# A two-layer decoder on one core: the last lot of experts without constant matmuls, and layer 0's attention with its queries and values in other slots

## The diff under test

The constant matmuls of the last lot go. In steps 0 to 2 of layer 0's attention the MLA queries of the next pair come right behind the logits, ahead of the transposes; of the sliding-window query halves, one each stands in steps 0, 1 and 3 instead of 0, 1 and 2; the second half of the sliding-window values moves from step 3 to step 4. VectorE and ScalarE read them one step later to match, and the two ring slots are freed a step later. Some semaphores are merged (two signals of the same pair of engines, told apart by their count).

```diff
--- before.py
+++ after.py
@@ -565,7 +565,7 @@
                 return best[:, :, i]
 
             step(dve, V.tensor_reduce(col(0), G, AX.X, ALU.max))
-            V.tensor_tensor(rt[:, 1, :, 0:NG], G, wide(col(0), NG), ALU.subtract).then_inc(sem("glog_ready"), 1)
+            V.tensor_tensor(rt[:, 1, :, 0:NG], G, wide(col(0), NG), ALU.subtract).then_inc(sem("logs_ready"), 1)
 
             def first_max(x_, top, order, n_, tmp, mark):
 
...
@@ -589,7 +589,7 @@
             step(dve, V.tensor_reduce(col(3), rt[:, 4, :, :], AX.X, ALU.max))
             first_max(rt[:, 4, :, :], 3, c("first32"), EXPERTS, rt[:, 5, :, :], rt[:, 7, :, :])
             V.tensor_tensor(mem[:, :, :], rt[:, 6, :, :], rt[:, 7, :, :], ALU.add).then_inc(sem("members"), 1)
-            V.tensor_tensor(st[:, 10:12], col(3), col(2), ALU.subtract).then_inc(sem("gap_ready"), 1)
+            V.tensor_tensor(st[:, 10:12], col(3), col(2), ALU.subtract).then_inc(sem("logs_ready"), 1)
 
 
             def marked(dst, i, values):
...
@@ -782,8 +782,6 @@
                 q.used(ins, g, e)
                 if e == 0 and g == 0:
                     pe_turn_weights(pe, q, it)
-                if g and e < LOT - 1:
-                    keep_warm(6, bank[1])
             pe.wait_ge(B.free[0], upto[q.l][0])
             for e in range(LOT):
                 pe.wait_ge(sem("part_ready"), split_lots(q, g) * LOT + e + 1)
...
@@ -1102,7 +1100,7 @@
                     nc.scalar.activation(u[:, tt, :].rearrange("p (k d) -> p d k", k=KD),
                                          h[:, tt, :].rearrange("p (d k) -> p d k", k=KD), ACT.Copy,
                                          scale=st[:, 4 + tt:5 + tt])\
-                      .then_inc(sem(f"u{tt}_ready"), 1)
+                      .then_inc(sem("tokens_scaled"), 1)
 
             def swa_values(tt):
                 src = B.read(act, ("swv", tt))
...
@@ -1155,7 +1153,7 @@
                     ins.then_inc(sem("exp_ready"), 1)
 
                 for i in range(STEPS[l]):
-                    if l == 0 and i == 4:
+                    if l == 0 and i == 5:
                         swa_values(1)
                     if l == 1 and i in (8, 9):
                         in1_read(act, nc.scalar, i + 2)
...
@@ -1174,11 +1172,11 @@
 
                 ffn_norm(2 * l + 1)
 
-                act.wait_ge(sem("glog_ready"), l + 1)
+                act.wait_ge(sem("logs_ready"), 2 * l + 1)
                 nc.scalar.activation(rt[:, 1, :, 0:GROUPS], rt[:, 1, :, 0:GROUPS], ACT.Exp)\
-                  .then_inc(sem("gexp_ready"), 1)
-                act.wait_ge(sem("gap_ready"), l + 1)
-                nc.scalar.activation(st[:, 12:14], st[:, 10:12], ACT.Exp).then_inc(sem("gapexp_ready"), 1)
+                  .then_inc(sem("powers_ready"), 1)
+                act.wait_ge(sem("logs_ready"), 2 * l + 2)
+                nc.scalar.activation(st[:, 12:14], st[:, 10:12], ACT.Exp).then_inc(sem("powers_ready"), 1)
 
                 act_lots(act, main[l], LOTS * l, range(LOTS - 2))
                 act.wait_ge(sem("rounds_known"), l + 1)
...
@@ -1373,7 +1371,7 @@
                             mla_queries(i)
                         if i == 1:
                             swa_queries(0)
-                        if i == 3:
+                        if i == 4:
                             swa_queries(1)
                         if 8 <= i < 12:
                             into_h("out", i - 8)
...
@@ -1687,6 +1685,8 @@
                     for pair in range(HEADS):
                         if starts(l, pair) == i:
                             logits(pair)
+                    if l == 0 and i < 3:
+                        mla_queries(i + 1)
                     for pair in range(HEADS):
                         if starts(l, pair) + 2 == i:
                             turned_weights(pair)
...
@@ -1694,12 +1694,12 @@
                         if ends(l, pair) == i:
                             weighted(pair)
                     if l == 0:
-                        if i < 3:
-                            mla_queries(i + 1)
-                            swa_queries((i + 1) // 2, (i + 1) % 2)
-                        if i == 2:
+                        if i in (0, 1, 3):
+                            j = min(i + 1, 3)
+                            swa_queries(j // 2, j % 2)
+                        if i == 3:
                             slot_freed(("in", 0, 1))
-                        if i == 3:
+                        if i == 4:
                             swa_values(1)
                             slot_freed(("in", 0, 2))
                         if 7 <= i < 11:
...
@@ -1744,8 +1744,7 @@
                 routed(1, 0)
                 routed(1, 1)
                 keep_warm(10, bank[7])
-                for tt in range(TT):
-                    pe.wait_ge(sem(f"u{tt}_ready"), l + 1)
+                pe.wait_ge(sem("tokens_scaled"), TT * (l + 1))
 
                 pe.wait_ge(sem("members"), l + 1)
                 o = B.begin(pe, ("rank", l))
```

More of the change, by code:

```diff
@@ L604, in route @@
             step(dve, ins)
-            dve.wait_ge(sem("gexp_ready"), l + 1)
+            dve.wait_ge(sem("powers_ready"), 2 * l + 1)
             step(dve, V.tensor_reduce(col(4), rt[:, 1, :, 0:NG], AX.X, ALU.add))
-            dve.wait_ge(sem("gapexp_ready"), l + 1)
+            dve.wait_ge(sem("powers_ready"), 2 * l + 2)
             step(dve, V.scalar_tensor_tensor(out=col(5), in0=st[:, 12:14], scalar=1.0, in1=col(4),
@@ L1073, in mix_norm @@
                         B.release(ins, ("uT", i // 2, "mix", 2 * tt + 1))
-                act.wait_ge(sem("ss_act"), 3 * (i // 2) + 1)
+                act.wait_ge(sem("ss_act"), 4 * (i // 2) + 1)
                 deviations(i)
@@ L1094, in ffn_norm @@
                 squares(i, 1, 1, st[:, 7:8]).then_inc(sem("ss_act"), 1)
-                act.wait_ge(sem("ss_act"), 3 * l + 3)
-                nc.scalar.activation(st[:, 1:2], st[:, 7:8], ACT.Identity, bias=st[:, 1:2]).then_inc(sem("ss_sum"), 1)
-                act.wait_ge(sem("ss_sum"), l + 1)
+                act.wait_ge(sem("ss_act"), 4 * l + 3)
+                nc.scalar.activation(st[:, 1:2], st[:, 7:8], ACT.Identity, bias=st[:, 1:2]).then_inc(sem("ss_act"), 1)
+                act.wait_ge(sem("ss_act"), 4 * l + 4)
                 nc.scalar.activation(st[:, 2:4], st[:, 0:2], ACT.Sqrt, bias=st[:, 8:9],
```

## What the kernel has to compute

```python
for layer in range(2):
    u = rms_norm(h, norm_mix[layer])
    h = h + (even_mixer if layer == 0 else odd_mixer)(u, ...)
    u = rms_norm(h, norm_ffn[layer])
    h = h + hier_moe(u, ...)
return rms_norm(h, norm_final)

def even_mixer(u, ...):        # layer 0: 8 MLA heads and 8 sliding-window heads
    cq, ckv, kr, qs, ks, vs = split(u @ w_in)
    q = rms_norm(cq, g_q) @ w_qb        # MLA queries, from the low-rank cq
    kv = rms_norm(ckv, g_kv) @ w_kvb
    o_a = mla_attention(q_nope, rope(q_rope), k_nope, rope(kr), v)
    o_b = swa_attention(qs, ks, vs, sinks, rel_table)    # window of 128
    return concatenate([o_a, o_b]) @ w_out

def hier_moe(u, ...):          # 4 groups of 8 experts; a token uses 2 experts of its best group
    h = silu(u @ w_gate[e]) * (u @ w_up[e])          # 1024 -> 256
    return sum over e of combine[:, e] * (h @ w_down[e])   # 256 -> 1024
```

## The kernel as it stood

| | |
|---|---|
| median of 3 runs | 706.01 us (705.52 to 706.7) |
| profiled execution | 706.38 us, span 704.5 us |
| TensorE (PE) busy | 627.0 us, 89% of the span |
| VectorE (DVE) busy | 257.8 us, 37% |
| ScalarE (ACT) busy | 129.1 us, 18% |
| transfers | 240.76 MB, mean 342 GB/s |
| chain that ended last | PE 68%, DMA 16%, SyncE's queue 9%, DVE 4% |
| of it, constant matmuls | PE bank L738, 2% |

### Its profile

The page is one execution under the profiler, slowest core; times in us unless marked ns, Lnnn a source line. Parts: engine busy times, 40 slices in busy tenths (PEclk is TensorE's granted clock), DMA queues, the critical chain, the costliest instruction groups (busy, mean ns, idle before and its releaser), DMA issues.

```text
span 704.5 us, 8649 instructions
## 1 busy us (share of the span) xinstructions
PE 627.0 (89%) x3470; PEld 331.8 (47%) x3470; DVE 257.8 (37%) x748; ACT 129.1 (18%) x304; POOL 13.8 (2%) x16
## 2 busy tenths in 40 slices
PE   8999899999994967898999999999999886695994
PEld 6887547333331313343875875456443332231442
DVE  2546725444421304122201525427434440422304
ACT  2045514200000000012103423313200000000012
POOL 1320000000000000000000000000000000000000
PEclk9999999999997989799999999999999997988998
DMA  9997069899999999999984123288899999999992
GB/s 335 426 376 254 40 274 423 329 422 419 421 421 422 420 421 421 419 411 391 412 316 196 42 85 139 95 357 359 366 420 422 421 421 421 422 421 417 420 382 95
DMA packets 38850, 240.76 MB, mean 342 GB/s; under 512 B 4144, under 2 KB 8736, under 8 KB 13584
## 3 DMA queue, kind: packets, MB, share of 16 engines
q1 hardware_dynamic: 36480, 233.04, 81.1%
q0 software_dynamic: 1792, 6.62, 2.6%
q10 hardware_dynamic: 528, 0.44, 0.2%
HBM read 239.01 MB, written 4.51 MB: 346 GB/s over the span
## 4 chain that ended last, share of the span: by engine, by line
PE 68%; DMA 16%; SPq 9%; DVE 4%; issue 1%; ACT 1%; DVEq 0%; ACTq 0%
PE bank L1456 31%; PE bank L741 30%; DMA ring<-in_up 15%; SPq L915 7%; PE bank L738 2%; SPq L921 1%; PE bank L765 1%; PE bank L1467 1%; DMA h<-in_x 1%; PE bank L1647 1%; DVE h L731 0%; PE bank L858 0%; PE bank L1649 0%; PE bank L1648 0%; DVE ring L1332 0%
## 5 line engine op out<-in xcount | busy, mean ns | idle before, releaser
L741 PE MATMUL bank<-ring,uT 128*32 128x512 f32 x1024 | 129.1, 656 | 52.4 <-DMA ring<-in_up 52.4
L741 PEld LDWEIGHTS bank<-ring,uT 128*32 128x32 f32 x1024 | 35.3, 119 | 138.2 <-issue 136.7
L1456 PE MATMUL bank<-uT,ring 128*128 128x256 f32 x400 | 89.7, 381 | 0.1
L1456 PEld LDWEIGHTS bank<-uT,ring 128*128 128x128 f32 x400 | 75.0, 190 | 11.7 <-issue 1.2
L709 DVE TENSOR_TENSOR silhs<-silhs,bank 128x256 f32<-128x256 f32 x16 | 6.7, 422 | 193.8 <-ACT silhs L539 193.8
L741 PE MATMUL bank<-uT,wT 128*128 128x512 f32 (+1 forms) x136 | 63.1, 588 | 0.2
L741 PE MATMUL bank<-u,sel 128*128 128x512 f32 x128 | 59.1, 605 | 1.3 <-DVE sel L664 1.3
L741 PE MATMUL bank<-ring,hT 128*32 128x512 f32 (+1 forms) x544 | 58.7, 570 | 1.0 <-DVE hT L713 1.0
L1456 PE MATMUL bank<-ring,u 128*128 128x512 f32 x128 | 57.8, 600 | 0.0
L731 DVE TENSOR_TENSOR h<-h,bank 128x512 f32<-128x512 f32 (+1 forms) x68 | 44.6, 656 | 17.7 <-PE bank L741 17.6
L539 ACT ACTIVATE silhs<-bank 128x256 f32<-128x256 f32 x16 | 6.1, 384 | 214.5 <-PE bank L741 214.4
(11 more groups left out here) (163 smaller groups left out, 563.8 us busy)
## 6 DMA issues: line engine op xcount, KB each, us to landing
ring<-in_gate SPq DMA_DIRECT2D x64, 1024.0 KB, 24.0
ring<-in_up SPq DMA_DIRECT2D x64, 1024.0 KB, 26.1
ring<-in_down SPq DMA_DIRECT2D x56, 1024.0 KB, 20.7
ring<-in_stream SPq DMA_DIRECT2D x12, 2048.0 KB, 21.3
ring<-in_down SPq DMA_DIRECT2D x8, 512.0 KB, 20.3
ring<-in_down SPq DMA_DIRECT2D x16, 256.0 KB, 7.4
bias_rows<-short_rows POOLq DMA_DIRECT2D x2, 1536.0 KB, 27.7
ring<-bias_rows POOLq DMA_DIRECT2D x2, 1024.0 KB, 16.1
```

The source lines that it names most:

```text
L741: return nc.tensor.matmul(o, lhsT, rhs, start=start, stop=stop, **kw)
L1456: return carry(nc.tensor.matmul(o, lhsT, rhs, start=start, stop=stop, **kw))
```

## On the chip

The kernel now needs 0.66% less time.

The changed kernel takes 701.35 us (700.8 to 703.74, 4 runs) against 706.23 us for the kernel before (now 4 runs): 4.9 us less, a ratio of 0.9934 with a 95% interval of 0.991 to 0.9958. The forecast was 697.0 us with a range of 694.5 to 701, so the direction held and the size did not. The profiled execution is the slowest of the four (703.74 us, span 701.9 us); a second profile of the same kernel, in the experiments, took 701.54 us.

The account below looks back on a forecast made before the run. The prediction took TensorE's chain in each layer's last expert lot as what matters most, its gain limited by the saturated transfer queue: 706.0 - 9.6 (last lots) - 0.2 (attention) = 696.2, plus 0.8 for late landings, 697.0 us, range 694.5 to 701.

Parts of the forecast that it names:

- the constant matmuls lie on the path, and that transfers take back part of their 8.4 us a layer: Last lot of each layer's experts: removing 3 x 2.8 = 8.4 us, not all won because the transfer queue is saturated.
- the last lot wins 4.8 us a layer: Last down quarter waits for data until about 326.2 instead of starting at 331.09; 9.6 us for both layers.
- The forecast's path: Layer 0's last lot: third expert done near 312.5, fourth 314.3 to 316.2, down products near 320, last quarter about 326.2.
- The mean rate: Down weights (4 MiB) and last lot's weights (8 MiB) behind 284.42 us, at about 421 GB/s, until about 314.3.
- the 6.5 that 314.3 promised: Layer 0's fourth expert, starting at 320.8 us before, would wait for its weights only until 314.3.
- The last down quarter was to start when its own data had landed: Layer 0's last lot: 4 MiB of columns at 350 to 390 GB/s until about 326; the quarter waits until about 326.2.
- the lower clock is only a rare way to a slower kernel: Pausing TensorE runs last products and layer 1's projection start at half speed, attention loses 2 us: 708 us; slower 0.03.
- the attention's order is worth 0.2 us: Layer 0's attention: estimated between 0.7 us lost and 1 us won, 0.2 us won taken.
- Both effects: Layer 0's attention: 2.05 us of values move from ahead of fifth to sixth logits; step 2 loses product hiding query pass.
- The sum: Whole kernel: 706.0 - 9.6 - 0.2 = 696.2, plus 0.8, predicted 697.0 us; faster 0.94.
- 0.8 for late landings: Whole kernel: 0.8 us added to 696.2 for transfers landing later than rates say.

## Review

### Why the forecast had the direction right and the size wrong

The main cause of the 4.9 us: in the last lot of each layer's experts TensorE no longer spends 3 x 2.8 = 8.4 us on constant matmuls (whose results nothing reads) between the experts. With that edit alone the kernel took 701.34 us against 706.34, which is the whole gain; with the attention's new order alone it took 706.58.

The main cause of its being 4.9 and not 16.8 us: the weights of the last lot land too late for it. In the first profile of the changed kernel the third expert of layer 1 waited 1.64 us and the fourth 3.14 us for its weights, and the third quarter of the down weights held TensorE up for 0.65 us more, so that 3.1 to 3.2 us of the 8.4 were left. With 3.9 MB of transfers ahead of that lot taken away (part of the down weights of the lot before it, which these kernels leave out) the lot won 8.34 us, and the changed kernel took 696.14 us, 10.4 less than the kernel before with the same transfers taken away (706.57).

Point by point:

- **That the constant matmuls lie on the path, and that transfers take back part of their 8.4 us a layer.** Right, and shown by the two kernels with shortened transfers: before the change the shortening brings nothing (ratio 0.9995), after it the lot wins 8.3 us instead of 3.1.
- **That the last lot wins 4.8 us a layer.** Wrong, and this is the step that failed: 3.1 to 3.2 us were won in layer 1 in the two profiles of the changed kernel, and 2.0 and 2.8 in layer 0. The forecast's path (experts, then the fourth's weights, then the data of the last down quarter) had two terms mis-sized. Times in a lot are counted from the start of the lot ahead of it, 284.67 us in layer 0 before the change.
  - The fourth expert was to get its weights at 314.3 us, from bytes over a mean rate (12.6 MB at 421 GB/s). They land at 316.2 already in the trace before: the last up transfer was issued at 286.66 and took 29.5 us. The mean rate was the wrong tool. In layer 1 the fourth expert started 4.03 us earlier, not the 6.5 that 314.3 promised. From 285.1 to 317.0 us of the changed kernel the trace shows 414 GB/s, about 13.2 MB moved. An estimate from that: some 0.6 MB of later transfers went ahead of the last bytes waited for, 1.5 us at 421 GB/s, and the rest is the rate, which had fallen to 377 GB/s at the end. The Trainium skill, in "DMA: Bandwidth & Descriptors", section "Queues, rings and completion order", says that a copy is split over the rings of up to 16 DMA engines and that completion is not first in, first out for one issuing engine; the surplus of 0.6 MB agrees with that, though no run here isolated it. The Trainium skill's "Perfetto Trace Analysis", section "DMA Optimizations", gives transfers under 2 KB an overhead each. Here, while the column transfers with rows of 2 KiB and then 1 KiB were under way, 339 to 390 GB/s moved where the others had 421; no run separates the two row lengths.
  - The last down quarter was to start when its own data had landed, at 326.2 us. But the third quarter comes first, and in layer 1 TensorE waited for it until 39.9 us after the lot ahead had started. Behind that wait stand its own matmuls and the combine of the first half, 2.92 us in all (687.82 to 690.74), which the forecast had let run during the wait. Counted from the start of layer 0's lot ahead, that gives 284.7 + 39.9 + 2.9 = 327.5 us, not 326.2. This wait took another 0.85 us of the 4.03, which leaves the 3.18 of the first profile. It ends last, so weights of the fourth expert that landed sooner would not have moved the lot's end as long as the third quarter landed where it did; that follows from the order of the waits and was not run.
- **That the lower clock is only a rare way to a slower kernel.** Half right. It does not make the kernel slower, but in both profiles of the changed kernel TensorE, after the wait of 3.06 us, ran the fourth expert of layer 0 in 3.64 and 3.56 us instead of 1.92, and the granted clock was 0.61 to 0.71 over 315 to 320 us: of its two levels, 1.2 and 2.4 GHz, the lower for most of that stretch. With six constant matmuls put inside the wait it stayed at 1.00, and the way to the last quarter was 0.7 to 1.5 us shorter. The wait does not force the fall: in the changed kernel with the transfers of layer 1 shortened, layer 0 waited the same 3.06 us at a clock of 1.00, and its last lot won 3.48 us. The forecast had priced the clock at nothing in the likeliest case. Whether it shows in the time stays open: the kernel with the filled wait took 700.86 us against 701.49, inside the spread of both.
- **That the attention's order is worth 0.2 us.** Wrong in sign, of little weight. It costs 0.6 us in the trace: the fourth pair's logits wait 0.99 us for VectorE's query pass, since the product that stood between is gone, and the sixth logits come at 68.75 us instead of 67.34, behind the moved values. Both effects had been named; their balance was guessed, and the guess could have been made from the rows: the work ahead of the sixth logits is the same in both orders, so the gain at the fifth could not last. In the time it is not to be told from nothing (ratio 1.0002, 0.9985 to 1.0019).
- **The sum.** Two profiles of the changed kernel give 2.4 us in layer 0's last lot (mean of 2.04 and 2.80) and 3.1 in layer 1's, less 0.6 in the attention: 4.9 us, what was measured. That it fits to the tenth is partly luck: the parts of the first profile add up to 4.6 us and its span is 2.6 us shorter than before, those of the second to 5.3 and its span is 4.8 shorter. The forecast had 9.6 + 0.2 - 0.8 = 9.0; its 0.8 for late landings stood against 3.2 us that two lots at 3.2 instead of 4.8 us lack.

What stays open: in the first profile of the changed kernel the 1.35 us that layer 0 ended earlier were gone before layer 1's last lots (647.89 against 647.27 us), and the second profile kept 1.7 of its 2.1 us. Part of the loss stands beside a clock of 0.85 around 473 to 485 us, ahead of layer 1's first lot; the rest was not traced. The clock fell there too in the profiles of the two kernels with the filled wait (0.95 and 0.79) and with the shortened transfers (0.94 and 0.80), and stood at 1.00 in the second profile of the changed kernel.

### What to carry to other kernels

When work that nothing needs is taken off one engine beside a saturated transfer queue, ask when each next operand lands and read it from the trace, issue time plus time to landing of that very transfer; bytes over a mean rate missed it by 1.9 us here, where 6.5 us were to be won. Then walk the new order of waits to the end of the stage, since an operation that stands behind a wait in program order cannot fill it. And work moved from ahead of one waiting reader to ahead of the next one only moves the wait, if both readers lie on the path.

### What the hardware showed that was not expected

The same wait, 3.06 to 3.14 us between the third and the fourth expert, was followed by the lower clock in layer 0 and by the full clock in layer 1, in both profiles of the changed kernel. And layer 0 itself went both ways: after a wait of 3.06 us the fourth expert took 3.21 us in the kernel with only the constant matmuls taken out, and 1.92 us in the changed kernel with layer 1's transfers shortened. The Trainium skill, in "TensorE: Matmul & The Clock Gate", section "What's actually happening", calls the cold stretch at a kernel's start run-variable, as the gate's watching does not start with the kernel's work; equal waits and unequal clocks in the middle of a kernel agree with that, though no run here shows the cause.

The clock also fell elsewhere, with no last lot near. In the profile of the changed kernel with six constant matmuls inside the wait, ahead of layer 0's first lot (from:to and length in us, busy time and count of each engine, then granted clock, share of transfers and GB/s):

```profile
112.00:118.00 6.00, 6.00 (x44) 5.74 (x43) 2.36 (x9) 4.30 (x7) 0.00 (x0) 0.81 1.01 419
118.00:125.00 7.00, 7.00 (x28) 5.90 (x26) 4.71 (x31) 3.05 (x4) 0.00 (x0) 0.68 1.02 425
```

TensorE is recorded as busy all the time there. The matmuls that rank the tokens for the experts come there at 124.11 us, in the second profile of the changed kernel, with a clock of 1.00, at 121.52. These 2.6 us are over half of the spread of the runs of the kernel with the filled wait (699.8 to 704.4 us), and more than the attention's part of the change.
